# A third buffer for the residual tiles of the two layer norms in a two-layer decoder trunk

## The diff under test

Two views of the scratch memory are added. `xt_w`, a full tile, lies where the down-projection weights are loaded later in the stage; it takes the third residual tile of the first norm. `xt_s`, a tile of 128 columns, lies between the two old buffers, over the end of a buffer that the convolution has done with by then; it takes the third tile of the second norm. Buffers and their semaphores go by i % 3 in place of i % 2. SyncE issues the loads of three tiles at the start of a norm, and the load of tile i + 3 behind the store of tile i; the second norm, with three tiles, has no load left that waits for a store.

```diff
     xtl = [A.alloc([128, KC, 512], lo=base + 16384), A.alloc([128, KC, 512], lo=base + 38912)]
+    xt_w = A.alloc([128, KC, 512], lo=lo_wdn)
+    xt_s = A.alloc([128, KC, 128], lo=base + 32768)
...
-    xt_in = [[new(f"xt_in{i}{p}") for p in range(4)] for i in range(2)]
-    xt_out = [[new(f"xt_out{i}{p}") for p in range(4)] for i in range(2)]
+    xt_in = [[new(f"xt_in{i}{p}") for p in range(4)] for i in range(3)]
+    xt_out = [[new(f"xt_out{i}{p}") for p in range(4)] for i in range(3)]
+
+    def xt_of(tag, i):
+
+        if i % 3 < 2:
+            return xtl[i % 3]
+        return xt_w if tag[1] == 1 else xt_s
...
     def ln_load_sp(tag, tiles, src, i):
         c0, n = tiles[i]
         for p in range(4):
-            if i >= 2:
-                xt_out[i % 2][p].wait_ge(sp, (tag, i - 2, p))
-            sp.dma_start(out=xtl[i % 2][:, 2 * p:2 * p + 2, 0:n], in_=src[:, 2 * p:2 * p + 2, c0:c0 + n]).then_inc(
-                xt_in[i % 2][p].h, xt_in[i % 2][p].tick((tag, i, p), 16))
+            if i >= 3:
+                xt_out[i % 3][p].wait_ge(sp, (tag, i - 3, p))
+            sp.dma_start(out=xt_of(tag, i)[:, 2 * p:2 * p + 2, 0:n], in_=src[:, 2 * p:2 * p + 2, c0:c0 + n]).then_inc(
+                xt_in[i % 3][p].h, xt_in[i % 3][p].tick((tag, i, p), 16))
...
         for i in range(len(tiles)):
             ln_store_sp(tag, tiles, dst, i, to_xb)
-            if i + 2 < len(tiles):
-                ln_load_sp(tag, tiles, src, i + 2)
+            if i + 3 < len(tiles):
+                ln_load_sp(tag, tiles, src, i + 3)
 
     def stores_done(eng, tag, tiles):
-        for i in range(max(0, len(tiles) - 2), len(tiles)):
+        for i in range(max(0, len(tiles) - 3), len(tiles)):
             for p in range(4):
-                xt_out[i % 2][p].wait_ge(eng, (tag, i, p))
+                xt_out[i % 3][p].wait_ge(eng, (tag, i, p))
...
             ln_load_sp(tag, tiles, mid, 0)
+            ln_load_sp(tag, tiles, mid, 2)
             ln_sp(tag, tiles, mid, dst, to_xb)
...
             ln_load_sp((l, 1), WO_TILES, src, 1)
+            ln_load_sp((l, 1), WO_TILES, src, 2)
             ln_sp((l, 1), WO_TILES, src, mid, True)
```

More of the change, by code:

```diff
@@ L1446, in ln_pool_ @@
         for i, (c0, n) in enumerate(tiles):
-            xt = xtl[i % 2]
+            xt = xt_of(tag, i)
             for p in range(4):
@@ L1462, in add @@
             n = tiles[i][1]
-            xt = xtl[i % 2]
-            xt_in[i % 2][dc // 2].wait_ge(dve, (tag, i, dc // 2))
+            xt = xt_of(tag, i)
+            xt_in[i % 3][dc // 2].wait_ge(dve, (tag, i, dc // 2))
             ln_mm.wait_ge(dve, (tag, "p", i, dc))
@@ L1480, in sub @@
             n = tiles[i][1]
-            x = xtl[i % 2][:, dc, 0:n]
+            x = xt_of(tag, i)[:, dc, 0:n]
             if dc == 0:
@@ L1528, in square @@
                 ln_mm.wait_ge(act, (tag, "s", i - 1, dc // 2))
-            step(act.activation(sqt[:, dc, 0:n], xtl[i % 2][:, dc, 0:n], AF.Square), "sq", i, dc)
+            step(act.activation(sqt[:, dc, 0:n], xt_of(tag, i)[:, dc, 0:n], AF.Square), "sq", i, dc)
         def std(i):
@@ L1570, in ln_store_sp @@
             ln_act.wait_ge(sp, (tag, "xbw", i, p) if to_xb else (tag, "y", i, 2 * p + 1))
-            sp.dma_start(out=dst[:, 2 * p:2 * p + 2, c0:c0 + n], in_=xtl[i % 2][:, 2 * p:2 * p + 2, 0:n]).then_inc(
-                xt_out[i % 2][p].h, xt_out[i % 2][p].tick((tag, i, p), 16))
+            sp.dma_start(out=dst[:, 2 * p:2 * p + 2, c0:c0 + n], in_=xt_of(tag, i)[:, 2 * p:2 * p + 2, 0:n]).then_inc(
+                xt_out[i % 3][p].h, xt_out[i % 3][p].tick((tag, i, p), 16))
     def ln_sp(tag, tiles, src, dst, to_xb):
```

## The program it belongs to

```python
def trunk_layer(x, st_re, st_im, st_pool, st_conv, start_pos, p):
    mix, h_re, h_im, v_rows, pool_buf = token_mix(x, st_re, st_im, st_pool, start_pos, p)   # ... merged @ p['w_o']
    x1 = layer_norm(ALPHA * x + mix, p['ln1_g'], p['ln1_b'])
    ff, conv_buf = conv_ffn(x1, st_conv, p['ffn_w_up'], p['ffn_conv_w'], p['ffn_conv_b'], p['ffn_w_down'])
    x2 = layer_norm(ALPHA * x1 + ff, p['ln2_g'], p['ln2_b'])
    return x2, h_re, h_im, v_rows, pool_buf, conv_buf

def layer_norm(x, g, b):
    mu = jnp.mean(x, axis=-1, keepdims=True)
    var = jnp.mean(jnp.square(x - mu), axis=-1, keepdims=True)
    return (x - mu) * lax.rsqrt(var + LN_EPS) * g + b

def conv_ffn(x, past, w_up, conv_w, conv_b, w_down):
    h = x @ w_up
    ...                                    # causal depthwise convolution of width 3
    val, gate = y[..., :D_FF], y[..., D_FF:]
    out = (jax.nn.gelu(gate) * val) @ w_down
    return out, hc[:, -(FFN_CONV - 1):]
```

## The kernel as it stood

| | |
|---|---|
| median of 3 runs | 3003.77 us (2999.43 to 3107.48) |
| profiled execution, device time | 3002.13 us |
| its span, slowest core (all cores 2970.3 to 3001.1) | 3001.1 us |
| TensorE matmul busy | 2112.3 us (70%) |
| VectorE busy | 1669.0 us (56%) |
| ScalarE busy | 1130.3 us (38%) |
| GpSimd busy | 476.6 us (16%) |
| chain that ended last | PE 43%, DVE 19%, issue 10%, ACT 9%, SPq 9%, DMA 7% |
| mean granted TensorE clock, slowest core | 0.861 |

### Profiler output for the unedited kernel

One profiled execution on the slowest core, in us unless ns is written; L12 is line 12 of the kernel. 1 busy time (PEld: TensorE's weight loads), 2 busy tenths in 40 slices (PEclk: granted clock), 3 DMA queues, 4 the chain that ended last, 5 costly groups with the idle time before them and its releaser, 6 DMA issues.

```text
span 3001.1 us, 34921 instructions; the slowest of 8 cores (2970.3 to 3001.1 us)
## 1 busy us (share of the span) xinstructions
PE 2112.3 (70%) x11947; PEld 1076.4 (36%) x12136; DVE 1669.0 (56%) x2469; ACT 1130.3 (38%) x1552; POOL 476.6 (16%) x564
## 2 busy tenths in 40 slices
PE   4456438997568786876854555399974786978776
PEld 1234314443233344443421433144432332534433
DVE  7067425444657735775453783354446576367735
ACT  1221134332455615553243111432234655256523
POOL 1445400001100000000105553000011000100001
PEclk9767669998879998998977777699986898989988
DMA  9721651132357303331175116212242653133202
GB/s 169 88 26 24 59 128 35 31 59 78 113 150 120 63 29 113 57 53 32 36 173 71 28 25 120 62 31 46 44 127 98 153 98 75 36 92 57 43 29 81
DMA packets 253614, 220.92 MB, mean 74 GB/s; under 512 B 130304, under 2 KB 206848, under 8 KB 249088
## 3 DMA queue, kind: packets, MB, share of 16 engines
q0 software_dynamic: 28432, 91.76, 18.2%
q1 hardware_dynamic: 225008, 126.91, 17.0%
HBM read 247.86 MB, written 61.33 MB: 103 GB/s over the span
## 4 chain that ended last, share of the span: by engine, by line
PE 43%; DVE 19%; issue 10%; ACT 9%; SPq 9%; DMA 7%; POOL 2%; DVEq 0%; ACTq 0%; POOLq 0%; another core or an unknown queue 0%
PE psa L1656 12%; PE psa L1174 11%; PE psa L1685 9%; PE psa L1183 4%; DVE arena L1781 4%; DVE arena L731 4%; ACT arena L1541 3%; SPq L611 3%; ACT arena L1715 3%; DVE arena L745 2%; DVE arena L1791 2%; ACT arena L1725 2%; DMA arena<-xT 2%; DVE arena L1485 2%; DMA arena<-res 1%
## 5 line engine op out<-in xcount | busy, mean ns | idle before, releaser
L1656 PE MATMUL psa<-arena 128*128 128x512 bf16 (+1 forms) x3448 | 663.6, 350 | 146.4 <-ACT arena L1715 138.9
L1781 DVE SCALAR_TENSOR_TENSOR arena<-arena 128x1184 f32<-128x1184 f32 (+1 forms) x352 | 465.7, 1366 | 209.1 <-ACT arena L1725 209.1
L1656 PEld LDWEIGHTS psa<-arena 128*128 128x128 bf16 x3520 | 315.3, 98 | 493.4 <-issue 175.8
L1174 PE MATMUL psa<-arena 128*128 128x512 bf16 (+1 forms) x1882 | 392.9, 351 | 93.0 <-DVE arena L1220 54.2
L1685 PE MATMUL psa<-arena 128*128 128x512 bf16 (+2 forms) x2092 | 347.6, 327 | 80.5 <-DVE arena L1791 79.0
L1725 ACT ACTIVATE arena<-arena 128x1184 f32<-128x1184 f32 (+1 forms) x176 | 229.7, 1307 | 299.1 <-DVE arena L1770 163.3
L1466 DVE SCALAR_TENSOR_TENSOR arena<-arena,psa 128x512 f32<-128x512 f32 (+2 forms) x176 | 96.4, 557 | 367.7 <-PE psa L1685 212.6
L1529 ACT ACTIVATE arena<-arena 128x512 bf16<-128x512 f32 (+2 forms) x176 | 92.0, 531 | 514.9 <-DVE arena L1466 511.3
L1195 ACT ACTIVATE arena<-psa,arena 128x512 f32<-128x512 f32 (+1 forms) x240 | 149.1, 623 | 339.5 <-PE psa L1174 329.1
L1174 PEld LDWEIGHTS psa<-arena 128*128 128x128 bf16 x1920 | 174.8, 99 | 278.0 <-issue 101.3
L1685 PEld LDWEIGHTS psa<-arena 128*128 128x128 bf16 x2112 | 186.0, 101 | 237.7 <-issue 93.7
(11 more groups left out here) (144 smaller groups left out, 2431.4 us busy)
## 6 DMA issues: line engine op xcount, KB each, us to landing
arena<-w_up POOLq DMA_DIRECT2D x88, 512.0 KB, 6.0
res<-arena SPq DMA_DIRECT2D x44, 512.0 KB, 3.0
arena<-res SPq DMA_DIRECT2D x40, 512.0 KB, 5.7
arena<-w_m POOLq DMA_DIRECT2D x16, 1088.0 KB, 9.1
arena<-ufd SPq DMA_DIRECT2D x8, 1088.0 KB, 13.7
ufd<-arena SPq DMA_DIRECT2D x16, 512.0 KB, 5.5
ys<-arena SPq DMA_DIRECT2D x32, 256.0 KB, 2.5
arena<-ys SPq DMA_DIRECT2D x128, 64.0 KB, 2.2
```

The costliest lines, as they stand in the source:

```text
L1174: i_ = pe.matmul(pgt, w[:, 3 * k + i, :], xb[:, k, c0:c0 + n], start=k == 0, stop=k == KC - 1)
L1656: i_ = pe.matmul(out, wup[ui % 3][:, k, j, :], xb[:, k, c0:c0 + n], start=k == 0, stop=k == KC - 1)
L1781: step(dve.scalar_tensor_tensor(o, h[:, j, t:W + t], s_[:, c_:c_ + 1], o, ALU.mult, ALU.add), 1 if t == 2 else None)
```

## Timing with the edit

New time over old: 0.9762, so faster.

| | before | after |
|---|---|---|
| median time | 3001.6 us (2 runs: 2999.43, 3003.77) | 2929.4 us (4 runs) |
| ratio, 95% interval | | 0.9762 [0.9739, 0.9786] |
| profiled execution, device time | 3002.13 us | 2929.13 us |
| its span, slowest core | 3001.1 us | 2928.0 us |
| spans of all cores | 2970.3 to 3001.1 us | 2901.9 to 2928.0 us |

The change made the kernel faster by 2.4%, some 71 us (0.0238 x 3001.6). The lines of the kernel after are eight further down: L1466 is now L1474, L1475 is L1483.

A forecast was written before the change was run, and what follows sets the result against it. The prediction took a loop of store, load and adds through two buffers to set the pace; 58 us from first norms plus 27 us from second, less 7 us, gave 2926 us, between 2900 and 2960.

The forecast's parts named there:

- the loop: Residual tiles' two buffers: ScalarE finishes a tile, its store precedes the next-but-one tile's load, and VectorE's adds wait; 115.1 us.
- the two first norms: Steps between variances shrink from 34.8 to about 24 us; 29 us gained a norm, 58 us for both.
- the four second ones: Each second norm waits 9.87 us for its small tile; 7 us of it gained, 27 us for four.
- crowded start: At a norm's start the third load shares DMA engines with the second and up-projection weights; part of 7 us off.
- the 7 us: Taken off the 85 us sum for shared DMA engines, GpSimd awaiting the second load, and ScalarE perhaps holding up the square root.
- The step that failed: First norm: with early loads, only TensorE's last sums, some 1.5 us, stand between last square and variance; 10.9 us a tile.
- The way to the slower side: Third load delays the first two some 8 us in each norm, no waits shrink: about 3030 us; chance of slower 0.03.

## Afterwards

### Why the prediction was right about the loop, and which step of its sum failed

**The cause.** The kernel became faster because the loads of the residual tiles start earlier. With two buffers the load of a tile had to wait until the tile two before was normalized and stored, and VectorE's program has the variance of one tile behind the third add of the next, so a late load stopped the normalization too. VectorE's waits for loads fell from 115.1 to 14.0 us. With three buffers, but every load started as late as before, the kernel took 3000.9 us and nothing was gained. The prediction named this loop, and that these waits lie on the path that sets the end. Both held: the ten steps from one tile's variance to the next one's that had such a wait gave 73.9 us (2.2 came back behind two of them), and the time went down by 71.

**Time and size.** Forecast were 2926 us, within 2900 to 2960, and a loss of 78 us; measured were 2929.4 us and 71 us. That they lie so close is in part luck. The prediction gave 58 us to the two first norms, 27 us to the four second ones, and took off 7 us for a crowded start and for ScalarE. The first norms gave 49 us by the steps, and 49 us when the third buffer was given to them alone. The second norms gave 24.8 us by the steps, less 2.2 us behind them, and 27 us when the third buffer was given to them alone. The crowded start cost 3.3 us. So the first norms were put 9 us too high, and the 7 us, taken off for other reasons, covered part of it.

**The step that failed.** The prediction let only TensorE's last sums, about 1.5 us, stand between a tile's last square and its variance once the load came early, and so made the new step, from variance to variance, about 24 us in the first norm. It put at nothing the projection that the third add needs. It said itself that the variance stands behind this add, but asked of the add only whether its load had come. TensorE's program has that projection behind the last sums, so it cannot run ahead. Between last square and variance there are 4.75 us (786.49 to 791.24) in the step from tile 1 to tile 2: the sums, then a projection of eight matmuls in 3.20 us, then the third add. On the mean of the eight cores it is 3.5, 4.8 and 2.4 us in the three steps. The other part of the step, which the prediction took from the trace before (770.40 to 792.47, 22.07 us), held exactly: 22.07 us in all three. Together they are the measured steps of 25.5, 26.9 and 24.5 us.

Before the change the projections were done when the load came (in a second norm three adds ran back to back in 0.90 us after 9.87 us of waiting), so the trace showed no wait for them there. After it, VectorE's waits for the first norm's projection rose from 39.7 to 65.9 us. With the variance put ahead of the third add, 1.0 to 1.3 us are left between last square and variance, near the 1.5 forecast, and a first norm became 5 to 6 us shorter; the kernel took 0.9718 of the time before where the change alone had 0.9762. The projection is not gone from the loop even so: the third add then waits for it behind the variance (1.62 us in the third step of one core) and holds up the subtractions.

**The second norms.** The prediction took 7 us of gain from a wait of 9.87 us. That is the longest of the four; the others on this core were 8.40, 7.46 and 6.54 us. The four steps gave 7.4, 6.9, 5.7 and 4.8 us on the mean of the eight cores, and here too the third add now waits for its projection (2.47 us in the first of them).

**The 7 us taken off.** The crowded start is real, but smaller: 3.3 us for both first norms. In layer 0 the wait for the second tile's load was 12.06 us on the chain of waits where it had been 9.43, and GpSimd's first work moved from 718.81 to 721.43 us with it. A third tile's load now runs beside it: the DMA engines were busy for 0.99 of that wait's time (709.0 to 720.9 us), where it had been 0.88 (709.0 to 718.3). ScalarE did not hold up the reciprocal of the full tiles: it starts as soon as VectorE is through with the subtractions (799.51 us, where those end at 799.49).

**The way to the slower side.** It had the third load delay the first two by a whole tile's transfer, some 8 us in each norm, while no wait shrank, and put that at about 3030 us; eight us in each of the six norms would be 48 us, or about 3052. The first load came as before (VectorE waited 7.26 us for it, then 7.37), the second 2.6 us later, and the waits shrank by 101 us.

The Trainium skill, in "Perfetto Trace Analysis", section "Optimization Strategy", says that a gap that repeats over a stretch, on the engine that should be saturated, can mean that there isn't enough memory for the next tile to be allocated, and names the buffer count. This trace agrees, though VectorE was busy for only 56% of the span: its gaps of about 10 us before the adds went with a third buffer. The buffer alone, with the loads issued as late as before, left them (107.4 us). It was the issue that had to move.

### What to carry to other kernels

A wait for a load behind a store is worth counting tile by tile: ten such waits of about 10 us gave 71 of the 100 us that they showed. What a wait gives back is its length less the wait for the next thing that the same instruction needs, so list all inputs of the instruction that waited, not only the one that came last. Where an in-order engine has work on the old tile behind work on the new one, look whether the old tile's work can stand first; here that gave about 13 us more, by ratios whose intervals just touch.

### What the runs showed of the hardware

In the first of the four second norms, the step from tile 1 to tile 2 was not the same on all cores after the change. At the end of that norm TensorE does one piece of the next up projection (16 matmuls of 512 columns) before its last sums. TensorE's timeline, kernel before and then kernel after, both on core 4 (start us, us, instructions [idle before, releaser]):

```profile
1158.83 3.40 PE L1656 MATMUL psa<-arena 128*128 128x512 bf16 x15 [1.84 <-DVE arena L1496]
```

```profile
1132.95 6.54 PE L1664 MATMUL psa<-arena 128*128 128x512 bf16 x16 [2.50 <-DVE arena L1474]
```

The granted clock by stretches, kernel after, core 4 (stretch: us, busy us of PE, PEld, DVE, ACT and POOL, PEclk, DMA share, GB/s):

```profile
1125.00:1129.00 4.00, 2.58 (x46) 2.58 (x47) 3.97 (x5) 0.31 (x1) 0.00 (x0) 1.00 0.08 27
...
1133.00:1139.50 6.50, 6.50 (x20) 2.35 (x21) 0.79 (x2) 6.41 (x11) 0.37 (x1) 0.55 0.43 163
1139.50:1142.00 2.50, 2.50 (x15) 1.17 (x13) 2.14 (x10) 0.82 (x2) 0.00 (x0) 1.00 0.55 205
```

The piece ran mostly at 1.2 GHz (0.55 granted), after TensorE had been idle for 2.50 us, and took 3 us longer. So it was on five of the eight cores, each after some 2.5 us of idle time (2.50 to 2.51; 2.88 where the record of one matmul is missing); on the other three, and on all eight cores of the kernel before, the idle time was 1.2 to 1.9 us and the piece took 3.4 to 3.6 us, at full clock. With the third buffer in the second norm alone, one core showed 2.72 us of idle time (again with one record missing) and kept the full clock, so the idle time just before is not all of it. This is 1.8 of the 2.2 us that came back; the rest is the same in the first half of layer 1's second norm, on one core (6.56 us after 2.51 us of idle time). TensorE's idle time before the piece grew with the change; why by more on these cores than on the others was not tried.

The same two levels show in the first norm of layer 0, in the projections that the third add waits for. The granted clock over eight matmuls in the first step and in the second, kernel after, core 4 (columns as above):

```profile
761.85:763.60 1.75, 1.75 (x10) 0.78 (x8) 0.00 (x0) 1.72 (x3) 0.32 (x1) 1.00 0.60 232
787.22:790.42 3.20, 3.20 (x9) 1.16 (x8) 0.00 (x0) 3.14 (x4) 0.32 (x1) 0.52 0.49 189
```

The lower clock makes the projection 1.5 us longer, and that is the difference between 3.3 and 4.8 us from last square to variance in these two steps.

The Trainium skill, in "TensorE: Matmul & The Clock Gate", section "What's actually happening", has the clock at 1.2 or 2.4 GHz by how busy the engine has lately been; the rows agree with the two levels (16 matmuls in 6.54 us, 409 ns each, at a granted 0.55, against 15 in 3.40 us, 227 ns each).
